# Another order of work for the phase that projects, scores and begins the top-k choice

**Profiler page.** The page is one execution under the profiler, slowest core; times in us unless marked ns, Lnnn a source line. Parts: engine busy times, 40 slices in busy tenths (PEclk is TensorE's granted clock), DMA queues, the critical chain, the costliest instruction groups (busy, mean ns, idle before and its releaser), DMA issues. The chain is left out here.

```text
span 3105.4 us, 45755 instructions
## 1 busy us (share of the span) xinstructions
PE 2963.6 (95%) x17935; PEld 2758.4 (89%) x17935; DVE 1505.5 (48%) x2566; ACT 994.2 (32%) x1768; POOL 699.4 (23%) x406
## 2 busy tenths in 40 slices
PE   8899799989999999999999999978999999999998
PEld 8889699879989999898989899977998999999897
DVE  4369588952444444434452256436144444444435
ACT  3377566761312122121231144423131212112122
POOL 2221110111222111111221255544121221111111
PEclk9999899999999999999999999999999999999999
DMA  4421612224111110101103323255311111010111
GB/s 140 108 69 57 180 32 42 42 78 145 51 55 41 41 54 27 54 27 54 41 14 140 102 94 101 89 180 190 120 51 55 41 41 53 28 54 27 54 37 65
DMA packets 196204, 222.97 MB, mean 72 GB/s; under 512 B 27794, under 2 KB 172114, under 8 KB 196067
## 3 DMA queue, kind: packets, MB, share of 16 engines
q1 hardware_dynamic: 155666, 157.13, 16.4%
q10 hardware_dynamic: 40400, 63.97, 6.3%
HBM read 171.11 MB, written 49.95 MB: 71 GB/s over the span
## 5 line engine op out<-in xcount | busy, mean ns | idle before, releaser
L770 DVE TENSOR_TENSOR h<-mlp_dn_acc,h 128x512 f32<-128x512 f32 x576 | 397.5, 691 | 339.5 <-PE mlp_dn_acc L740 339.5
L759 DVE TENSOR_TENSOR mlp_sq<-mlp_relu 128x384 f32<-128x384 f32 x192 | 165.8, 864 | 554.8 <-ACT mlp_relu L663 554.8
L663 ACT ACTIVATE mlp_relu<-mlp_up_acc 128x384 f32<-128x384 f32 x192 | 94.5, 492 | 562.7 <-PE mlp_up_acc L725 562.7
L725 PE MATMUL mlp_up_acc<-end_xT_hi,end_w_hi 128*128 128x384 f32 x768 | 257.9, 336 | 2.3 <-PEq L70 2.3
L725 PE MATMUL mlp_up_acc<-mid_xT_hi,mid_w_hi 128*128 128x384 f32 x768 | 257.6, 335 | 2.3 <-PEq L70 2.3
L725 PE MATMUL mlp_up_acc<-end_xT_lo,end_w_hi 128*128 128x384 f32 x768 | 257.7, 336 | 0.0
L725 PE MATMUL mlp_up_acc<-end_xT_hi,end_w_lo 128*128 128x384 f32 x768 | 257.7, 335 | 0.0
L725 PE MATMUL mlp_up_acc<-mid_xT_hi,mid_w_lo 128*128 128x384 f32 x768 | 257.4, 335 | 0.0
L725 PE MATMUL mlp_up_acc<-mid_xT_lo,mid_w_hi 128*128 128x384 f32 x768 | 257.4, 335 | 0.0
L740 PE MATMUL mlp_dn_acc<-mid_w_hi,mlp_hid_hi 128*128 128x512 f32 x576 | 224.7, 390 | 0.0
L740 PE MATMUL mlp_dn_acc<-mid_w_lo,mlp_hid_hi 128*128 128x512 f32 x576 | 224.5, 390 | 0.0
(11 more groups left out here) (304 smaller groups left out, 7330.8 us busy)
## 6 DMA issues: line engine op xcount, KB each, us to landing
mid_w_raw<-in_ffn_w_up ACTq DMA_DIRECT2D x15, 1024.0 KB, 5.4
mid_w_raw<-in_ffn_w_down ACTq DMA_DIRECT2D x15, 1024.0 KB, 4.9
end_w_raw<-in_ffn_w_up ACTq DMA_DIRECT2D x15, 1024.0 KB, 5.3
end_w_raw<-in_ffn_w_down ACTq DMA_DIRECT2D x15, 1024.0 KB, 5.0
mid_w_raw<-in_b_w_in SPq DMA_DIRECT2D x11, 1024.0 KB, 6.8
proj_w_raw<-in_a_w_in SPq DMA_DIRECT2D x8, 1024.0 KB, 6.0
att_q_in<-qT SPq DMA_DIRECT2D x16, 512.0 KB, 7.8
qT<-proj0b_stage SPq DMA_DIRECT2D x24, 192.0 KB, 1.8
```

Source lines behind the costliest of these rows:

```text
L663: act.activation(relu[:, u % 2, :], up_acc[:, u % 3, 0:GW], ACT.Relu).then_inc(relu_done, 1)
L725: mm = pe.matmul(up_acc[:, u % 3, 0:GW], w_up_s[a][:, k, j * P:(j + 1) * P], x_s[c][:, k, g * GW:(g + 1) * GW], start=(n == 0), stop=(n == ...
L759: dve.tensor_tensor(sq[:, u % 2, :], relu[:, u % 2, :], relu[:, u % 2, :], ALU.mult)\
L770: dve.tensor_tensor(cols, dn_acc[:, v % 3, :], cols, ALU.add).then_inc(added, 1)
```

**Starting point.**

| | us |
|---|---|
| median of 3 runs | 3108.33 (3107.26 to 3108.68) |
| the profiled execution | 3107.26, its span 3105.4 |
| first to last index matmul of the phase | 127.7 to 296.5 |
| first to last projection matmul of the phase | 105.1 to 321.5 |
| stretch 105 to 322: PE / DVE / ACT busy | 210.36 / 159.91 / 145.16 of 217 |
| stretch 150 to 200: PE / DVE busy | 48.87 / 28.05 of 50 |
| stretch 220 to 300: PE / DVE busy | 79.40 / 77.35 of 80 |
| stretch 580 to 640 (attention): PE / DVE busy | 55.51 / 57.59 of 60 |
| whole span: PE / DVE / ACT / POOL busy | 2963.6 / 1505.5 / 994.2 / 699.4 |

**Computes.**

```python
def dsa_attend(q, qi, wt, q_pos, k, v, ki, topk):
    s = jnp.einsum('bqhd,bld->bqhl', qi, ki).astype(jnp.float32) * (IDX_DIM ** -0.5)
    w = wt.astype(jnp.float32) * (IDX_HEADS ** -0.5)
    score = jnp.einsum('bqhl,bqh->bql', jax.nn.relu(s), w)          # 8 index heads
    limit = (q_pos // CHUNK + 1) * CHUNK
    score = jnp.where(adm[None], score, -jnp.inf)
    _, idx = lax.top_k(score, topk)                                  # 256 of the prompt's keys
    ...                                                              # softmax attention on the chosen keys
```

**Modification.** The list `plan` is put together in another way. Tiles, items and operations stay the same; their order, and how many rounds fall into this phase, change:

- before, a unit came after every four index items at first, then after every two or one; now an index item is followed by units only while the running estimate of TensorE's time is below that of VectorE's
- before, the two halves of a bit stood apart: `probe` (VectorE's step) at the head of a group, `count` (ScalarE's) after its index items and before its unit; now both are one entry, `bit`, right behind each unit, once tiles 7 and 6 are scored
- rounds are filled in after an index item or after a bit, up to 1 us below TensorE's estimate, with every cost of VectorE's fill and index items taken 1.14 times
- in the attention phase the rounds that are left begin at item 13 in place of 3

```diff
-        while items and len(items) > IH * len(CHOICE) - before_bits:
-            for _ in range(4):
-                more_pe, more_dve = index()
-                pe_time += more_pe
-                dve_time = max(dve_time, pe_time + 1.2) + more_dve
-            pe_time += unit()
-            dve_time += fill(pe_time - dve_time)
-        while units:
-            if bits:
-                plan.append(("probe", bits[0], 0))
-                dve_time += 0.8
-            if items:
-                dve_time += fill(pe_time + 0.6 - dve_time)
-            for _ in range(min(len(items), 2 if steps else 1)):
-                more_pe, more_dve = index()
-                pe_time += more_pe
-                dve_time = max(dve_time, pe_time + 1.2) + more_dve
-            if bits:
-                plan.append(("count", bits.pop(0), 0))
-            pe_time += unit()
-            dve_time += fill(pe_time - dve_time - 1.2)
+        SLOWER = 1.14
+        def bit(scored):
+            if bits and scored > max(NUMBER[t] for t in SEARCHED):
+                plan.append(("bit", bits.pop(0), 0))
+                return 0.9
+            return 0.0
+
+        def fill(scored):
+            took = 0.0
+            while dve_time + took < pe_time - 1.0:
+                more = a_round(scored)
+                if not more:
+                    break
+                took += SLOWER * more
+            return took
+
+        for t in CHOICE:
+            for ih in range(IH):
+                if to_add and to_add[0][1] == RR - 1:
+                    pe_time += add_sums()
+                for x in to_add:
+                    x[1] += 1
+                plan.append(("index", t, ih))
+                pe_time, dve_time = pe_time + 0.11 * (t + 1), dve_time + SLOWER * (0.15 * (t + 1) + 0.1)
+                dve_time += fill(NUMBER[t])
+                while units and pe_time < dve_time:
+                    took, more = unit(NUMBER[t])
+                    pe_time, dve_time = pe_time + took, dve_time + more
+        while units:
+            took, more = unit(len(CHOICE))
+            pe_time, dve_time = pe_time + took, dve_time + more
+            dve_time += fill(len(CHOICE))
@@ ScalarE's and VectorE's programs @@
-                    if kind == "count" and t < BITS:
+                    if kind == "bit" and t < BITS:
                         se.act_balance(act, t, filled)
-                    elif kind == "probe":
+                    elif kind == "bit":
                         se.dve_step(dve, t)
@@ attention phase @@
-        now = [left.pop(0)] if left and n >= 3 and n not in PARTS else []
+        now = [left.pop(0)] if left and n >= HEADS - 3 and n not in PARTS else []
```

More of the change, by code:

```diff
@@ L995, in project_and_score_phase, with round_of, a_round @@
         pe_time = dve_time = 0.0
+        SLOWER = 1.14
         PE_COST = {"s_new": 0.2, "s_turn": 0.5, "s_dots": 1.0}
[L997 to L1006, removed]
+        def round_of(t):
+            plan.append(("round", t, 0))
+            return 0.285 * (t + 1) + 0.27
+        def a_round(upto):
+            if not steps and not to_add and s_rounds:
+                plan.append(("s_round", s_rounds.pop(0), 0))
+                return 1.4
+            if rounds and NUMBER[rounds[0]] < upto:
+                return round_of(rounds.pop(0))
+            return 0.0
         def add_sums():
@@ L1015, in add_sums, with unit @@
             return took
-        def unit():
+        def unit(scored):
             u = units.pop(0)
@@ L1024, in unit @@
                 took += sum(PE_COST.get(x[0], 0.0) for x in steps.pop(0))
[L1025 to L1033, removed]
+            return took, bit(scored)
@@ L1034, in a_round @@
+        def bit(scored):
+            if bits and scored > max(NUMBER[t] for t in SEARCHED):
+                plan.append(("bit", bits.pop(0), 0))
+                return 0.9
             return 0.0
-        def fill(room):
+        def fill(scored):
             took = 0.0
-            while took < room:
-                more = a_round()
+            while dve_time + took < pe_time - 1.0:
+                more = a_round(scored)
                 if not more:
                     break
-                took += more
+                took += SLOWER * more
@@ L1066, in project_and_score_phase @@
+        while units:
+            took, more = unit(len(CHOICE))
+            pe_time, dve_time = pe_time + took, dve_time + more
+            dve_time += fill(len(CHOICE))
         add_sums()
-        assert not steps and not items
+        assert not steps
         while bits:
-            plan.append(("probe", bits[0], 0))
-            plan.append(("count", bits.pop(0), 0))
+            bit(len(CHOICE))
         plan.extend(("s_round", r, 0) for r in s_rounds)
```

**Estimate beforehand.** TensorE was taken to bound the phase, with VectorE nearly full. A 29 us loss, less about 5 for buffers, less 4 given back, plus 1 in attention was written as +20 us: 3128 us, range 3112 to 3142.

**After the run.** Slower: a run takes 0.9% more time than it did.

The changed kernel took 3137.47 us (median of 4 runs, 3133.51 to 3142.05), the kernel before 3108.51 us beside it. The ratio is 1.009 (95% interval 1.007 to 1.0109), so it is slower by 0.9%, about 28 us. The profiled execution of the changed kernel took 3142.34 us, its span is 3140.5 us, 35.1 longer than the one before.

What follows compares the result with a forecast made beforehand.

Steps and rivals of the forecast that it cites:

- the ring: Wherever an index item follows a bit, VectorE idles: 4.1 us plus rounds per turn, 29 us less about 5 overall.
- Where the ring closes: Units 6 to 17 of the list: six wide lose 16 us, three plain narrow 7, three with steps 6.
- The long runs: Early bursts of index items in the phase, claimed to cost about what they do now; no term in the sum.
- The gain in the wide half: Units after the last index item: VectorE has some slack, giving back 4 us of 0.2 to 0.3 per unit.
- Attention: Attention phase: no early gain, being held by loads; rounds end some items later where VectorE is full, +1 us.
- The other side: Narrow half: VectorE idles without holding TensorE, and the 14% margin removes stalls; about 3101 us, chance of faster 0.09.

**Why the direction and the size were right, and which steps were not.**

The prediction was a slower kernel, 3128 us in a range of 3112 to 3142; it became 3137.47 us. The main cause is the one it named: ScalarE's count, now ahead of the next relu, closes a ring that makes VectorE and then TensorE wait, and moving it back took away some 18 of the 28 us. But several terms of the sum were wrong, in opposite directions.

**The main cause: a ring through VectorE and ScalarE.** The change joins ScalarE's count of a bit to VectorE's probe, right behind each unit. ScalarE then counts ahead of the next index item's relu, VectorE's next index sum waits for that relu, and the rounds and the next probe stand behind the sum. The prediction priced one turn of this ring at 4.1 us plus the rounds. The trace of the changed kernel shows 5.96 us with one round and 8.02 us with two, so a round adds 2.06 us and the rest of the ring is 3.9 us. With only the count moved back behind the index items the kernel took 3121.1 us, 1.0031 of the kernel before, where the whole change has 1.009: some 18 of the 28 us. With only the ring put into the kernel before, it took 3175.45 us, ratio 1.0202. So the place of the count is needed for most of the loss, and the ring by itself is enough to cause one. A part of its price that the prediction left out is the clock: behind a wait of 5.58 us TensorE ran at a granted clock of 0.50 to 0.57 until 233 us, with matmuls of 384 columns 0.32 us apart in place of 0.17, an estimated 2.1 us; with the count moved back the clock stayed at 1.00.

**Where the ring closes was wrong.** The prediction put one index item behind each of twelve units, six of them wide, and took 16 of its 29 us from the wide ones. In the real list only eight units have an index item behind their bit, all of them narrow; the last one stands behind the last narrow unit but one. The ring made VectorE wait eight times, 2.8 us each, 22.5 us together, all before 244 us. It was there, in the narrow half, that TensorE lost its time: 11.4 of the 16.5 us by which the phase got shorter with the count moved back lie before the first wide unit. The wide half lost 5.1 us, not in the ring but in one wait of 3.4 us for an evacuation, with a granted clock of 0.55 to 0.59 behind it. There ScalarE's count, ahead of the evacuation, waited for a probe that GpSimd's weight split had delayed by 4.4 us. The count of units came from adding up the list's costs, and that was too coarse.

**The long runs were priced at nothing.** The prediction said that the early bursts of index items "cost about what they do now". They cost some 7 of the 23.6 us in the phase. With the first 28 index items of the kernel before packed as in the change, and the other 20 one to a unit, it took 3121.77 us, ratio 1.0034 (1.0021 to 1.0046), +9.8 us in the phase, some 6.7 of them up to the first wide unit; most of the rest is one delayed probe among the wide units. With only the count moved back, the phase of the changed kernel was still 7.1 us longer than before. In the run of twelve items, VectorE needs 1.02 us for a sum over 768 keys and 0.88 over 640, where TensorE needs 0.7 and 0.6 for the dots, and 3.0 us where GpSimd runs a split at the same time. The two slots and three buffers hold some five items; a run of twelve outlasts them.

On this the trace agrees with the Trainium skill, page "SBUF — State Buffer", section "SBUF: two separate sides": a GpSimd instruction and a VectorE instruction in a two-port mode (or, where the GpSimd one reads SBUF, with two SBUF inputs) take a shared port pair exclusively, and the later one is blocked for the whole of the other. In the changed kernel a 128x768 tensor_scalar began at 166.28 us and took 2.97 us, ending 0.4 us after GpSimd's split, which ran from 163.62 to 168.83. How much of the 7 us is this blocking, and how much is VectorE's plain rate, was not separated.

**The gain in the wide half was not there.** The prediction gave back 4 us for stalls of 0.2 to 0.3 us a unit. In the changed kernel, evacuations of undisturbed wide units lie 4.16 us apart (338.44, 342.60, 346.76), so 24 need 99.8 us. Before, they took 108.8 us with 18 index items among them, worth some 7.7 us by the spacing of their matmuls (about 0.6, 0.46 and 0.35 us an item of tile 4, 3 and 2). That leaves 1 to 2 us of stalls in the whole half, not 4. A stall had been read where there was work.

**Attention** was put at +1 us, and the prompt tiles took 1.3 us more (277.3 against 276.0). The later start by itself, in the kernel before, cost 0.13% (0.04 to 0.23): it delays the end of the rounds. In the change it is cheaper, which fits the five more rounds done before attention (93 are left in place of 98). The prediction saw nothing in the first attention tile, and there it missed something. The tile took 67.0 and 67.8 us in the two kernels whose list for the phase is the old one, and 70.2, 70.4, 70.6 and 73.1 us in the four whose list is changed, whether the rounds start late or early; the granted clock there was 0.96 and 0.93 against 0.88 to 0.91. TensorE waits there for the cached keys from memory, 9.7 to 13.0 us in these traces. With one trace of each kernel, why the tile got longer stays open.

**The other side**, that VectorE idles without holding TensorE, did not come about: TensorE's wait for a slot rose from 0.4 to 12.0 us.

That the total fell inside the range is in part luck: errors cancelled. The ring was put at 24 us (29 less 5 for the buffers). Moving the count back gave 16.5 us in the phase and 18 us in the runs, 6 to 8 less, and only 11.4 of the 16.5 us lie where the ring closes. A gain of 4 us of which 1 to 2 existed at most, some 7 us of long runs that were left out, and the first attention tile stand on the other side. The sum itself, 29 - 5 - 4 + 1, gives 21 and was written as 20.

**What to carry to other kernels.**

When several engines walk one list in order, what matters about an entry's place is the chain it closes on each engine, not the sum of the costs: put the half of a feedback step that another engine does (here ScalarE's count) behind the work that feeds the next engine, and keep independent work (here the rounds) between asking and needing the answer. A cost model with one running total for each engine can't see this: it ends at 184.8 us for TensorE and 185.3 or 185.5 us for VectorE in the two lists, which differ by 23.6 us in the phase. And don't give the faster engine more consecutive items than the buffers hold; spread other work of that engine among them. When pricing a wait of TensorE, look at the granted clock behind it as well: here a wait of 5.58 us was followed by some 4 us at a granted clock of 0.50 to 0.57.

**What was not expected of the hardware.**

Very small VectorE instructions are held up by GpSimd too. A copy_predicated over 2 columns, 0.17 us elsewhere, took 4.52 us in the changed kernel, while GpSimd split weights from 245.92 to 250.53. In the kernel before with its first index items packed, one took 4.59 us, from 281.70, beside a split from 281.65 to 286.26.

```profile
245.84 0.15 DVE L875 TENSOR_TENSOR proj0b_accept<-proj0b_balance,proj0b_least 128x2 f32<-128x2 f32 x1
246.03 4.52 DVE L877 COPY_PREDICATED found<-proj0b_accept,proj0b_probe 128x2 uint32<-128x2 uint32 x1
250.58 0.17 DVE L880 TENSOR_SCALAR proj0b_probe<-found 128x2 uint32<-128x2 uint32 x1
```

In a chain of dependent steps such a delay is passed on in full; here it made ScalarE wait 5.01 us for the probe, and TensorE 3.4 us for the evacuation behind the count.
